# Gate and up of one FFN chunk as a single item, with seven block products in place of eight for two of its eight tile pairs

**Trace summary.** How to read it: one execution, slowest core, us unless ns; L and a number is a source line. 1 busy time by engine, 2 the same in 40 slices (tenths; PEclk the granted TensorE clock), 3 DMA queues, 4 the chain that set the end, 5 groups by cost and what they waited for, 6 DMA issues and landing times.

```text
span 2551.1 us, 33091 instructions
## 1 busy us (share of the span) xinstructions
PE 2541.9 (100%) x13440; PEld 2120.4 (83%) x13440; DVE 1516.3 (59%) x1818; ACT 1248.7 (49%) x1588; POOL 53.7 (2%) x68
## 2 busy tenths in 40 slices
PE   9999999999999999999999999999999999999998
PEld 9878888888888888888888888888888888888887
DVE  6787776555455555577578554656655545555556
ACT  5576655444344434466455454544644444443443
POOL 0150000000000000000000000000000000000000
PEclk9999999999999999999999999999999999999999
DMA  8543557666676666676655556776577666676664
GB/s 305 178 162 121 173 170 248 222 214 212 193 225 211 210 195 217 206 231 222 189 175 166 163 177 192 232 260 194 195 218 226 209 195 208 216 221 196 207 206 149
DMA packets 175560, 517.13 MB, mean 203 GB/s; under 512 B 17264, under 2 KB 50288, under 8 KB 174352
## 3 DMA queue, kind: packets, MB, share of 16 engines
q1 hardware_dynamic: 175264, 514.87, 63.6%
q10 hardware_dynamic: 144, 0.15, 0.0%
HBM read 493.58 MB, written 20.97 MB: 202 GB/s over the span
## 4 chain that ended last, share of the span: by engine, by line
PE 99%; DVE 1%; ACT 0%; issue 0%; DVEq 0%; ACTq 0%
PE ps L518 98%; PE ps L522 1%; DVE h L1742 0%; DVE W L1739 0%; DVE wlo L1739 0%; DVE W L1742 0%; ACT W L1170 0%; ACT whi L1170 0%; DVE scr L1739 0%; ACT L1170 0%; ACT scr L1170 0%; ACT sm L1170 0%; DVE sm L2294 0%; DVEq L2734 0%; DVE sm L2279 0%
## 5 line engine op out<-in xcount | busy, mean ns | idle before, releaser
L1739 DVE TENSOR_TENSOR wlo<-raw,whi 128x1024 fp32r<-128x1024 f32 x884 | 1080.2, 1225 | 942.2 <-ACT whi L1170 937.6
L1170 ACT ACTIVATE whi<-raw 128x1024 fp32r<-128x1024 f32 x884 | 933.3, 1058 | 1070.8 <-PE ps L518 1060.1
L518 PE MATMUL ps<-whi,xx 128*128 128x512 f32 x4160 | 1284.5, 390 | 0.0
L518 PEld LDWEIGHTS ps<-whi,xx 128*128 128x128 f32 x4160 | 777.9, 188 | 161.1 <-issue 0.7
L518 PE MATMUL ps<-wlo,xx 128*128 128x512 f32 x2080 | 809.6, 389 | 0.0
L518 PEld LDWEIGHTS ps<-wlo,xx 128*128 128x128 f32 x2080 | 390.4, 188 | 81.5
L518 PE MATMUL ps<-whi,hlo 128*128 128x512 f32 (+1 forms) x952 | 370.1, 389 | 0.1
L518 PE MATMUL ps<-whi,hhi 128*128 128x512 f32 (+1 forms) x952 | 368.8, 387 | 0.0
L518 PE MATMUL ps<-wlo,hhi 128*128 128x512 f32 (+1 forms) x952 | 368.7, 387 | 0.0
L518 PE MATMUL ps<-xx,whi 128*128 128x512 f32 (+1 forms) x1088 | 310.9, 373 | 0.1
L518 PEld LDWEIGHTS ps<-xx,wlo 128*128 128x128 f32 x960 | 180.4, 188 | 37.0
(11 more groups left out here) (168 smaller groups left out, 916.9 us busy)
## 6 DMA issues: line engine op xcount, KB each, us to landing
raw<-in_gu SPq DMA_DIRECT2D x352, 512.0 KB, 4.3
raw<-in_w_in SPq DMA_DIRECT2D x256, 512.0 KB, 4.0
raw<-in_dn SPq DMA_DIRECT2D x176, 512.0 KB, 4.3
raw<-in_w_out SPq DMA_DIRECT2D x32, 512.0 KB, 3.7
W<-blocks SPq DMA_DIRECT2D x128, 128.0 KB, 2.6
raw<-in_w_up SPq DMA_DIRECT2D x32, 512.0 KB, 3.7
raw<-in_w_o SPq DMA_DIRECT2D x32, 512.0 KB, 4.4
blocks<-W SPq DMA_DIRECT2D x20, 512.0 KB, 6.5
```

The lines of the kernel that those rows point to most:

```text
L518: return e.matmul(o, l, r, start=start, stop=stop, skip_group_check=skip)
L1170: return e.activation(o, i, f, **kw)
L1739: return e.tensor_tensor(o, a, b, op)
```

**Starting point.**

| what | value |
|---|---|
| time, median of 3 runs | 2552.71 us |
| lowest to highest | 2552.44 to 2553.16 us |
| span of the profiled execution | 2551.1 us |
| PE busy | 2541.9 us (100%), 13440 matmuls |
| VectorE (DVE) busy | 1516.3 us (59%) |
| ScalarE (ACT) busy | 1248.7 us (49%) |
| PE's share of the chain that ended last | 99% |
| granted PE clock in the 40 slices | 9 tenths or more in each |
| transfers of the main queue | 63.6% of 16 engines' span, mean 203 GB/s |

**Computes.**

```python
D_MODEL = 2048
SEQ = 256
D_FF = 5632
...
    v = rmsnorm(h, ffn_norm_w[l])                                     # block 1
    h = h + (jax.nn.silu(v @ w_gate[l]) * (v @ w_up[l])) @ w_down[l]
...
    h = rms_norm(x, norm_ffn_pre[l])                                  # block 2
    gate, up = jnp.split(h @ w_ffn_in[l], 2, axis=-1)
    x = x + rms_norm((jax.nn.silu(gate) * up) @ w_ffn_down[l], norm_ffn_post[l])
```

**Modification.** Gate and up of chunks 1 to 10 become one item of 16 units, in which a unit of gate and the unit of up with the same tiles alternate. Its two outputs accumulate in four banks; products that more than one output needs go to the other four, and duos alternate between the two halves of PSUM. For tile pairs 2 and 5 the block matrix product (two token blocks x two tiles, by two tiles x gate and up) is made with Strassen's seven products: VectorE forms four sums of weight blocks (`Tf`) for each such pair, ScalarE and VectorE split them, and the sums of x are formed once per block (`x_sums`). Four additions on VectorE (`corrections`) and one copy on ScalarE join the products that several outputs share; the end of the item adds them to both outputs, applies Silu in place and multiplies. The order of the items changes too: the whole of the next chunk, not its gate alone, stands ahead of each down group. The two tiles in a unit of weights are stored with the second first.

```diff
@@ -12,6 +12,7 @@
 FF = 5632
 NCH = FF // CH
 GROUPS = [(0, 4), (4, 8), (8, 11)]
+SEVEN = [2, 5]
 NRAW = 5
 NSPL = 4
...
     def pairs(a, b):
         return [[k, k + 1] for k in range(a, b, 2)]
+
+    def duo(name, srcs):
+        d = sum(it["kind"] == "duo" for it in items)
+        it = dict(name=name, kind="duo", ks=pairs(0, KT), nc=CH, op="x", first=len(units), n=KT, d=d)
+        items.append(it)
+        for u in range(KT):
+            p = u // 2
+            seven = d * len(SEVEN) + SEVEN.index(p) if p in SEVEN else None
+            units.append(dict(item=it, u=u, ks=it["ks"][p], src=srcs[u % 2][p], n=2 * CH, seven=seven))
 
     def chunk(name, src, kind):
         if name in HALVES:
@@ -80,6 +90,8 @@
                 g, c = int(nm[3]), int(nm[5])
                 c0, c1 = GROUPS[g]
                 item(nm, dn[c][2 * c0:2 * c1], "tok", pairs(0, 4 * (c1 - c0)), CH, "h")
+            elif nm[3:] != "0":
+                duo(nm, [gu[a][int(nm[3:])] for a in range(2)])
             else:
                 item(nm, gu[nm[2] == "u"][int(nm[3:])], "tok", pairs(0, KT), CH)
 
...
@@ -102,12 +114,11 @@
 def ffn_names(b):
 
     for g, (c0, c1) in enumerate(GROUPS):
-        for c in range(c0, c1):
-            if c == 0 or c > c0:
-                yield f"{b}fg{c}"
+        if c0 == 0:
+            yield f"{b}fg0"
+            yield f"{b}fu0"
+        for c in range(c0 + 1, min(c1 + 1, NCH)):
             yield f"{b}fu{c}"
-        if c1 < NCH:
-            yield f"{b}fg{c1}"
         for c in range(4):
             yield f"{b}fd{g}_{c}"
 
...
@@ -405,6 +425,12 @@
             n = int(nm[5] if nm[2] == "d" else nm[3:])
             return 4 * (n - [a for a, z in GROUPS if a <= n < z][0]) if nm[1:3] == "fu" else 4 * n
 
+        def back(nm):
+
+            if nm[1:3] == "fu":
+                return 42 if nm[3:] in ("4", "8") else 10
+            return 6 if nm in ("1os2", "1fd2_2") else 7
+
         def by_tiles(ap):
 
...
@@ -454,13 +480,25 @@
 
             return two(scr[:, 1, 0:512]) if nm[1] in "cx" else W_(18512 if nm[0] == "1" else 0, 2, T)
 
+        place, b0 = [], 2
+        for it in items:
+            nm = it["name"]
+            if it["kind"] == "duo" or nm[1:3] == "fd" and nm[5] == "0":
+                b0 = 0 if b0 >= 4 else 4
+            else:
+                b0 = 0 if nm[1:] == "fd2_1" else b0 ^ 2
+            place.append(b0)
...
+
+            def duo_unit(i, it, u):
+
+                p, side, d = u // 2, u % 2, it["d"]
+                q = it["first"] + u
+                n0, s0 = place[i], 4 - place[i]
+                if u == 0:
+                    claim(*range(n0, n0 + 4))
+                s_oh, s_ol, f0 = fill_of(it["name"])
+                w = slot(q)
+                x = [[[xx[:, k, a, tb * 128:tb * 128 + 128] for a in range(2)] for tb in range(2)] for k in it["ks"][p]]
+                on.wait_ge(s_hi, q + 1)
+                on.wait_ge(s_oh, f0 + it["ks"][p][1] + 1)
+                on.wait_ge(s_ol, f0 + it["ks"][p][1] + 1)
+                n = units[q]["seven"]
+                if n is None:
+                    for kk in range(2):
+                        c0 = 512 - 512 * kk
+                        for tb in range(2):
+                            m = three(ps[:, n0 + 2 * side + tb, :], x[kk][tb], [a[:, c0:c0 + 512] for a in w],
+                                      u < 2 and kk == 0, p == KT // 2 - 1 and kk == 1, (s_lo, q + 1))
+                    m.then_inc(s_unit, 1)
+                    return
+                j = n % len(SEVEN)
+                a, z = j == 0, j == len(SEVEN) - 1
+                low, high = [[v[:, c0:c0 + 512] for v in w] for c0 in (0, 512)]
+                sx = [[Sx[j][:, v, t, :] for v in range(2)] for t in range(4)]
+                tw = [[tsp[:, v, t, :] for v in range(2)] for t in range(4)]
+                if side == 0:
+                    if a:
+                        claim(*range(s0, s0 + 4))
+                    three(ps[:, s0, :], x[0][0], high, a, z, (s_lo, q + 1))
+                    three(ps[:, n0, :], x[1][0], low, False, False, (s_lo, q + 1)).then_inc(s_unit, 1)
+                    return
+                nx = (nm_layer(it["name"]) - 1) * len(SEVEN) + j
+                on.wait_ge(s_sxh, nx + 1)
+                on.wait_ge(s_sxl, nx + 1)
+                three(ps[:, n0 + 2, :], sx[3], low, False, False, (s_lo, q + 1)).then_inc(s_unit, 1)
+                on.wait_ge(s_th, 3 * n + 1)
+                three(ps[:, s0 + 1, :], sx[0], tw[0], a, z, (s_tl, 3 * n + 1))
+                three(ps[:, s0 + 3, :], sx[2], tw[1], a, z, (s_tl, 3 * n + 1))
+                on.wait_ge(s_th, 3 * n + 2)
+                three(ps[:, s0 + 2, :], sx[1], tw[2], a, z, (s_tl, 3 * n + 2))
+                on.wait_ge(s_th, 3 * n + 3)
+                three(ps[:, n0 + 1, :], x[1][1], tw[3], False, False, (s_tl, 3 * n + 3)).then_inc(s_T, 1)
+                if z:
+                    freed[s0] = (s_e11, d + 1)
+                    for b in range(s0 + 1, s0 + 4):
+                        freed[b] = (s_e, d + 1)
+
             def first_unit(i, it):
 
                 banks = pair_of(i)
...
@@ -1179,7 +1285,16 @@
                 if q == turn:
                     on.wait_ge(*ev["2ub3"])
                 it = units[j]["item"]
-                if it["kind"] == "thin":
+                n7 = units[j]["seven"]
+                if n7 is not None and j % 2 != it["first"] % 2:
+                    act(slot(q)[0][:, 0:512], raw[:, j % NRAW, 0:512]).then_inc(s_hi, 1)
+                    on.wait_ge(s_T, n7)
+                    on.wait_ge(s_ts, 3 * n7 + 1)
+                    act(tsp[:, 0, 0:2, :], Tf[:, 0:2, :]).then_inc(s_th, 1)
+                    for t in (2, 3):
+                        on.wait_ge(s_ts, 3 * n7 + t)
+                        act(tsp[:, 0, t, :], Tf[:, t, :]).then_inc(s_th, 1)
+                elif it["kind"] == "thin":
                     act(thin_slot(it)[0], raw[:, j % NRAW, 0:n].rearrange("p (k n) -> p k n", k=KT)).then_inc(s_hi, 1)
                 else:
                     act(slot(q)[0][:, 0:n], raw[:, j % NRAW, 0:n]).then_inc(s_hi, 1)
...
@@ -1266,13 +1383,16 @@
                 elif nm[:3] == "1os":
                     running.append(chunk_T("F", n, 3 if n == 3 else 1, C("fnw"), lambda tb: h[:, tb, n * 512:n * 512 + 512], (s_evd, ev[nm][1])))
                 elif kind == "fg":
-                    c = int(nm[3:])
                     on.wait_ge(s_rs, STAT["F" if nm[0] == "1" else "P"])
                     on.wait_ge(s_evd, ev["1os3" if nm[0] == "1" else "2ub3"][1])
-                    if c:
-                        on.wait_ge(*ev[f"{nm[0]}fu{c - 1}"])
                     scaled(nm, [G[:, tb, :] for tb in range(2)], banks, rs["F" if nm[0] == "1" else "P"], ACT.Silu)
                 elif kind == "fu":
+                    if it["kind"] == "duo":
+                        on.wait_ge(s_cc, 2 * it["d"] + 1)
+                        r = rs["F" if nm[0] == "1" else "P"]
+                        for tb in range(2):
+                            m = act(G[:, tb, :], G[:, tb, :], ACT.Silu, scale=r[:, tb:tb + 1])
+                        m.then_inc(s_gate, 1)
                     running.append(blocks_hi(nm) if nm in chunks else pairs_T(2, tile_of(nm)))
                 elif nm[:5] == "2fd0_":
                     on.wait_ge(s_unit, end[nm])
...
@@ -1316,6 +1436,21 @@
                     for tb in range(2):
                         square("Y", tb, n, banks[tb])
 
+            def corrections(i, it):
+
+                on.wait_ge(s_T, (it["d"] + 1) * len(SEVEN))
+                on.wait_ge(*ev[items[i - 1]["name"] if items[i - 1]["name"][2] == "u" else f"{it['name'][0]}fu{int(it['name'][3:]) - 1}"])
+                act(G[:, 0, :], ps[:, 4 - place[i], :]).then_inc(s_e11, 1)
+                yield
+
+            def x_sums(b):
+
+                for j in range(len(SEVEN)):
+                    on.wait_ge(s_sf, (b - 1) * len(SEVEN) + j + 1)
+                    act(Sx[j][:, 0], Sf[j]).then_inc(s_sxh, 1)
+                    yield
+                    yield
+
             def x_tiles(q):
                 on.wait_ge(s_c, 16)
                 on.wait_ge(s_xt[q], 16)
...
@@ -1752,8 +1889,33 @@
                 if j >= len(units):
                     return
                 q, n = j, units[j]["n"]
+                it = units[j]["item"]
+                n7 = units[j]["seven"]
+                if n7 is not None and j % 2 != it["first"] % 2:
+                    ra, rb = raw[:, (j - 1) % NRAW, :], raw[:, j % NRAW, :]
+                    hi, lo = slot(q)
+                    tl, th = tsp[:, 1, :, :], tsp[:, 0, :, :].bitcast(F)
+                    on.wait_ge(s_raw[j % NRAW], 16 * (j // NRAW + 1))
+                    if j % NRAW:
+                        both_ = raw[:, (j - 1) % NRAW:j % NRAW + 1, :].rearrange("p a b -> p (a b)")[:, 512:1536]
+                        tt(Tf[:, 0:2, :], two(both_), bc(rb[:, 512:1024], 1, [P, 2, 512]), SUB).then_inc(s_ts, 1)
```

(159 more changed lines are left out.)

**Predicted.** The prediction took PE to bound the kernel: 2552.7 us, less 27.2 us for 120 matmuls left out, plus 2 us of new waits, gave 2527.5 us, with a range of 2523 to 2541 us.

**After the run.** Faster: a run takes 1.0% less time than it did.

| | before | after |
|---|---|---|
| time, median of 4 runs | 2552.78 us | 2526.15 us |
| lowest to highest | 2552.44 to 2553.16 us | 2525.67 to 2526.44 us |
| profiled execution, span | 2551.1 us | 2524.6 us |
| PE busy, matmuls | 2541.9 us, 13440 | 2514.8 us, 13320 |
| VectorE busy | 1516.3 us | 1779.5 us |

The ratio is 0.9895, with a 95% interval of 0.9883 to 0.9908: 26.6 us faster. These are lines of the page after; the splits answer to the earlier trace rows.

A forecast was written before the change was run, and what follows sets the result against it.

The forecast's parts named there:

- the work taken from PE: On PE in gate and up: 120 matmuls fewer, all on the path, at 0.227 us each, 27.2 us.
- VectorE's price: On VectorE: sums, their splits, corrections and item's end add some 15 us per duo, from about 24 to about 38 us.
- The allowance for new waits: On PE: 0.1 us of new waiting per duo, 2 us in all.
- The raw buffers that are held longer: At weight transfers: a raw buffer is held longer; the next transfer, 4.3 us to landing, arrives about when needed.
- where the margin is thinnest: In VectorE's queue: first sums split roughly 1 us before PE wants them at pair 2, over 2 us at pair 5.
- The danger that the prediction named: At the 40 pairs: sums reach PE late, 0.8 us of waiting each, 2557.5 us; chance of slower 0.05.

**Why the prediction was right: PE's 120 matmuls, and a VectorE that stays in time.**

The changed kernel took 2526.15 us where 2527.5 was predicted.

**The main cause is the work taken from PE.** PE ran without a gap in gate and up before, and each matmul cost it 0.227 us (a unit of 12 every 2.72 us). Leaving out three in each of two pairs of tiles in 20 items of 16 units takes 120 away, and the sum said 27.2 us. Measured: 26.6 us with seven products in both pairs, 13.3 us with seven in pair 5 alone, and no difference (2553.35 against 2553.04 us) with the items, banks and order changed but all eight products kept in every pair. The gain is therefore that of the matmuls, 0.222 us for each. In the trace such an item takes 42.16 us, which is its 186 matmuls at 0.227 us, without a gap.

The Trainium skill ("TensorE: Matmul & The Clock Gate", section "Back-to-back issue gap") gives about 131 ns between sustained matmuls of 512 columns and 216 ns for an isolated one; by the first an estimate of the gain would be 15.7 us. The two differ here: the fp32r stream of this kernel shows 227 ns, at full clock, and the measured gain of 26.6 us follows that.

**VectorE's price was about right.** The prediction counted 15 us more per item, and the records show 263 us more over 20 items (1516.3 to 1779.5 us), 13.2 us each. Of the 42.16 us from pair 5 of one such item (a duo) to pair 5 of the next it was busy for 35.81 us, 85%, where 38 us, some 90%, was forecast.

The Trainium skill ("VectorE: DVE Perf Modes", section "The TRN2 errata") gives (N + 151) / 0.96 ns for a float32 tensor_tensor, 691 ns for 512 columns; an estimate by it for 1024 columns is 1224 ns. In the trace of before the splits of 1024 columns have a mean of 1225 ns and the additions of 512 columns, taken without other shapes, 683 ns (the profile's row with 691 ns mixes two shapes), so the trace agrees to about 1%.

**The allowance for new waits, 2 us, was too large.** The gain fell 0.6 us short of 27.2 us, and PE's waits over the whole span grew from 1.6 to 2.4 us. The two that are new lie in the first 11 us of the kernel (the same weight load stands at 250.13 us in the trace of before and at 250.82 us in that of after), none is at a pair with sums of weights, and one more, of 0.42 us in the weight loads, is at a split behind the sums of x. The raw buffers that are held longer cost PE nothing: transfers landed after 4.4 us against 4.3, and what ScalarE waited for weights of gate and up grew from 3.0 to 6.5 us in the whole span.

**One step missed, without harm to the sum: where the margin is thinnest.** The prediction followed VectorE's queue up to the sums and stopped there: 1 us to spare at pair 2, over 2 at pair 5. The trace shows more, 3.1 us (where a duo follows a duo) and 4.3 us. But the thin places are behind the sums, in ordinary work of the same queue: 1.7 us at the split of the second unit after pair 5, which also stands behind the transpose of the chunk before and its split on ScalarE, and 1.1 us at the last correction, whose banks the next item takes. With the first sums formed twice (1.2 us more per pair) the kernel took 2530.56 us, with three times 2568.89 us, with five times 2669.62 us, and with three times nearly every new wait was for a plain split or for the corrections, not for the sums. The danger that the prediction named was thus real, but of another size and in another place: 1.2 us more per pair cost 4.4 us, and 2.4 us more cost the whole gain. That the change as made stayed clear of these thin places was luck as far as the prediction goes, which never looked at them: 1.1 us, less than one more VectorE operation of 1024 columns, stood between the kernel and the first new wait.

The Trainium skill ("PSUM — Partial Sum Buffer", section "Engine vs sequencer instructions") says that VectorE and ScalarE work their queues strictly in order. The trace agrees: with 2.4 us of work added at the sums, the plain split of the second unit after pair 5 went from 1.7 us early to 0.8 us late.

**What to carry to other kernels.**

Where one engine is busy 100% at full clock, work taken from it is worth its spacing in the stream (0.222 us against 0.227 here), whatever the engines beside it pay, as long as they stay in time. Whether they do isn't read from their busy share, nor from the new operations alone: follow the queue until it has caught up, and take the smallest distance between an end and its use, because an in-order queue hands a delay on to everything behind it. That distance is a cliff: 1.2 us more per pair cost 4.4 us in all, twice that cost 42.7 us.

**What the runs showed of the hardware that was not expected.**

In the kernel with the first sums formed five times the granted clock of PE fell. Windows (stretch, length, PE, PEld, VectorE, ScalarE, POOL, granted clock, share of the DMA engines, GB/s) and PE's timeline:

```profile
550.00:555.00 5.00, 3.85 (x16) 2.43 (x14) 4.93 (x6) 1.57 (x2) 0.00 (x0) 1.00 0.00 0
555.00:560.00 5.00, 4.47 (x14) 3.46 (x14) 4.65 (x6) 3.73 (x6) 0.00 (x0) 0.66 0.52 175
560.00:565.00 5.00, 5.00 (x24) 4.14 (x23) 3.90 (x5) 1.99 (x2) 0.00 (x0) 1.00 1.02 351
```

```profile
523.47 1.89 PE L560 MATMUL ps<-spare,xsum 128*128 128x512 f32 x7 [0.53 <-DVE spare L1876]
...
553.91 0.50 PE L560 MATMUL ps<-wlo,xsum 128*128 128x512 f32 x1 [1.15 <-DVE wlo L1876]
...
555.66 3.32 PE L560 MATMUL ps<-spare,xsum 128*128 128x512 f32 x7 [0.53 <-DVE spare L1876]
```

After gaps of 1.15 and 0.53 us within 2 us, seven matmuls took 3.32 us; the same seven took 1.89 us at the pair before, with the same gap of 0.53 us ahead of them and none of 1.15 before it. The mean of 0.66 in that window lies between the two levels, 1.2 and 2.4 GHz: for part of it PE ran at the lower one. The trace of this execution has nine such falls, about 31 us at the lower level in all. So part of the 143.5 us is clock and not waiting (0.994 over the span, against 0.999 in the changed kernel), by an estimate from these 31 us at most half of them, some 15 us. The kernel's executions go the same way: the shortest took 2665.43 us at 0.997, the longest, which is the profiled one, 2672.71 us at 0.994. What it would have taken at full clock throughout was not measured.

A wait shows smaller in PE's own rows than in those of the weight loads: with the first sums formed three times, 0.86 us of waiting before a weight load stands as 0.42 us of idle PE. The matmul records ahead of it run on into the wait. The lost time is nearer to what the weight loads show.
